# Own token half first, first gate product early, and early places for the weight stream

## The edit

The last down product and the second norm take the half with the own tokens (columns 256 to 511) first. TensorE then does all five key products of that half, Q, the first merge gate product, the transposes of Q, and only then the four key products of the past half. The values of the own half follow; those of the past half come behind the compression, and the second merge gate product is in two parts around the steps that the first one stood beside. The norm's high and low parts are each made by one instruction per tile, own tokens by VectorE; the low part of the value weights moves from GpSimd to VectorE. The stream gets four more places, used only at its beginning, and another order: the first gate's blocks come second. Ten blocks are loaded before any is used. After the first 26 blocks the rotation has 14 places, as before. Places 6 and 7 now wait for the values, since the high value weights lie there.

```diff
-STREAM = Q + [n for both in zip(CW1["k"], CW1["v"]) for n in both] + GM[0] + GM[1] + UP[0] + UP[1] + OUT + GU[0]
+STREAM = Q + GM[0] + [n for both in zip(CW1["k"], CW1["v"]) for n in both] + GM[1] + UP[0] + UP[1] + OUT + GU[0]
...
-PLACE, FREED_BY = list(range(8)) + [8, 9], [0] * 10
-for _u in range(len(STREAM)):
-    if _u == len(Q):
-        PLACE += [10, 11, 12, 13]
-        FREED_BY += [0] * 4
-    PLACE.append(PLACE[_u])
-    FREED_BY.append(_u + 1)
+PLACE_KB = (74, 82, 90, 98, 58, 66, 106, 114, 150, 182, 158, 190, 166, 174, 130, 138, 32, 40)
+PLACES = len(PLACE_KB)
+
+ADA_A, ADA_B, U_A, U_B = 14, 15, 16, 17
+PLACE = [ADA_A, 0, U_A, U_B, ADA_B, 1, 2, 3, 4, 5]
+FREED_BY = [0] * 10
+for _place in (ADA_A, 0, 1, 2, 3):
+    FREED_BY.append(PLACE.index(_place) + 1)
+    PLACE.append(_place)
+PLACE += [8, 9, 10, 11]
+FREED_BY += [0] * 4
+for _slot in (8, 9, 11):
+    FREED_BY.append(_slot + 1)
+    PLACE.append(PLACE[_slot])
+PLACE += [12, 13, 6, 7]
+FREED_BY += [0] * 4
+while len(PLACE) < len(STREAM):
+    _slot = len(PLACE) - SLOTS
+    FREED_BY.append(_slot + 1)
+    PLACE.append(PLACE[_slot])
...
-    k.vhi = at("v_w_hi", [P, DT, 3 * P], F32R, 130)
+    k.vhi = at("v_w_hi", [P, DT, 3 * P], F32R, 106)
...
+    k.u2h = [at(f"u2_hi_{name}", [P, DT, HT], F32R, kb) for name, kb in (("own", 16), ("past", 32))]
+    k.u2l = [at(f"u2_lo_{name}", [P, DT, HT], F32R, kb) for name, kb in (("own", 24), ("past", 40))]
...
+OWN_HALF, PAST_HALF = 0, 1
...
+    return slice(HT, T) if half == OWN_HALF else slice(0, HT)
...
+def norm_y(k, s, dve, t, half):
+
+    i = half * DT + t
+    if i >= 3:
+        dve.wait_ge(s.s_ul, i - 2)
+    k.nc.vector.scalar_tensor_tensor(s.y[i % 3][:, :], k.hT[:, t, tokens_of(half)], k.gain[:, 1, t:t + 1],
+                                     s.bc[half][:, 0:HT], ALU.mult, ALU.mult).then_inc(s.s_y, 1)
+
+
+def norm_high(k, s, act, t, half):
+
+    i = half * DT + t
+    act.wait_ge(s.s_y, i + 1)
+    k.nc.scalar.activation(k.u2h[half][:, t], s.y[i % 3][:, :], ACT.Identity,
+                           bias=k.mod[:, 3 * DT + t:3 * DT + t + 1]).then_inc(s.s_uh, 1)
+
+
+def norm_low(k, s, dve, t, half):
+
+    i = half * DT + t
+    dve.wait_ge(s.s_uh, i + 1)
+    k.nc.vector.scalar_tensor_tensor(k.u2l[half][:, t], s.y[i % 3][:, :], k.mod[:, 3 * DT + t:3 * DT + t + 1],
+                                     k.u2h[half][:, t].bitcast(F32), ALU.add, ALU.subtract).then_inc(s.s_ul, 1)
...
+        V_BANK = (7, 4, 7, 2)
+        V_ORDER = (2, 3, 0, 1)
+        K_BANK = (0, 1, 4, 5, 6)
+        KB = K_TILES.index("kb")
+        K_DONE = {"kb": 1, "kc": 2, "vc": 3, "ks": 4, "kw": 5}
...
+                def load_stream(i):
+
+                    j = PLACE[i]
+                    if FREED_BY[i]:
+                        sp.wait_ge(s_used, FREED_BY[i])
+                    elif j == ADA_A:
+                        sp.wait_ge(s_ada_used, len(ADA_ORDER))
+                    elif j == 0:
+                        sp.wait_ge(s_up[0], GROUPS)
+                    elif j == U_A:
+                        sp.wait_ge(s_up[1], GROUPS)
+                    elif j == 2:
+                        sp.wait_ge(s_dn_mm, DT * GLAST)
+                    elif j == 4:
+                        sp.wait_ge(s_dn_mm, DT * GROUPS + DT)
+                    elif j == 8:
+                        sp.wait_ge(s_k, KTS)
+                    elif j == 12:
+                        sp.wait_ge(s_v, QT)
+                    sp.dma_start(k.slot[j][:, :], a.stream[i]).then_inc(s_slot[j], 16)
...
+                    if g == GLAST:
+                        load_stream(0)
                     load_dn(g)
...
-                pool.wait_ge(s_v_hi, 1)
-                split_lo(G, k.vlo[:, :, :], k.vraw[:, :, :], k.vhi[:, :, :], s_v_lo)
-                for t in range(1, DT - 1):
-                    if t == 2:
-                        power2(0)
-                    norm_sum(k, n2, pool, G, t, 1)
-                power2(1)
-
-                pool.wait_ge(s_bank, DT * GROUPS + DT)
+                power2(OWN_HALF)
+                pool.wait_ge(s_bank, DT * GROUPS)
                 G.tensor_copy(k.ho[:, :, :], k.hT[:, :, OWN0:T]).then_inc(s_ho, 1)
-
-                for t in range(DT):
-                    pool.wait_ge(n2.s_u32, DT + t + 1)
-                    G.tensor_copy(k.uo[:, t], n2.u32[t % 3][:, OWN0:T]).then_inc(s_uo, 1)
+                power2(PAST_HALF)
...
+                for t in range(DT):
+                    norm_high(k, n2, act, t, OWN_HALF)
+                    if 1 <= t <= 4:
+                        square2(PAST_HALF, t - 1)
+                for t in range(4, DT):
+                    square2(PAST_HALF, t)
+                act.wait_ge(s_dn_mm, DT * GROUPS + DT)
+                split_hi(k, act, k.vhi[:, :, :], k.vraw[:, :, :], s_v_hi)
+                act.wait_ge(s_used, len(Q))
+                for t in range(DT):
+                    norm_high(k, n2, act, t, PAST_HALF)
...
+                values_out(0)
+                values_out(1)
...
+                def own_tokens(t):
+
+                    V.tensor_scalar(k.uo[:, t], n2.y[t % 3][:, HT - OWN:HT], k.mod[:, 3 * DT + t:3 * DT + t + 1], None,
+                                    ALU.add).then_inc(s_uo, 1)
                 for m in range(DT):
-                    add_last(0, m)
+                    add_last(OWN_HALF, m)
                     if m >= 2:
-                        norm_sum(k, n2, dve, V, m - 1, 0)
-                add_last(1, 0)
-                add_last(1, 1)
-                mean2(0)
+                        norm_sum(k, n2, dve, m - 1, OWN_HALF)
+                add_last(PAST_HALF, 0)
+                add_last(PAST_HALF, 1)
+                mean2(OWN_HALF)
                 for m in range(2, DT - 2):
-                    add_last(1, m)
+                    add_last(PAST_HALF, m)
                 dve.wait_ge(n2.s_bc, 1)
+                dve.wait_ge(s_mod, 4)
                 for t in range(DT):
-                    if t == DT - 1:
-                        mean2(1)
-                    xn2(0, t)
+                    if t >= 3:
+                        dve.wait_ge(s_uo, t - 2)
+                    norm_y(k, n2, dve, t, OWN_HALF)
                     if t < 2:
-                        add_last(1, DT - 2 + t)
+                        add_last(PAST_HALF, DT - 2 + t)
+                    dve.wait_ge(n2.s_y, t + 1)
+                    own_tokens(t)
                     if t:
-                        norm_low(k, n2, dve, V, t - 1, 0)
-                norm_low(k, n2, dve, V, DT - 1, 0)
+                        norm_low(k, n2, dve, t - 1, OWN_HALF)
+                norm_low(k, n2, dve, DT - 1, OWN_HALF)
+                for t in range(1, DT - 1):
+                    norm_sum(k, n2, dve, t, PAST_HALF)
+                mean2(PAST_HALF)
+                dve.wait_ge(s_uo, DT)
                 dve.wait_ge(n2.s_bc, 2)
                 for t in range(DT):
-                    xn2(1, t)
+                    norm_y(k, n2, dve, t, PAST_HALF)
                     if t:
-                        norm_low(k, n2, dve, V, t - 1, 1)
-                norm_low(k, n2, dve, V, DT - 1, 1)
+                        norm_low(k, n2, dve, t - 1, PAST_HALF)
+                norm_low(k, n2, dve, DT - 1, PAST_HALF)
+                dve.wait_ge(s_v_hi, 1)
+                split_lo(V, k.vlo[:, :, :], k.vraw[:, :, :], k.vhi[:, :, :], s_v_lo)
...
+                def keys_of(half, kt):
+
+                    tiles = [i for i in range(KTS) if half == OWN_HALF or i != KB]
+                    pe.wait_ge(n2.s_uh, half * DT + kt + 1)
+                    for i in tiles:
+                        if half == OWN_HALF and kt == 0 and i == KB:
+                            pe.wait_ge(s_bank, DT * GROUPS + DT - 1)
+                        keys(i, kt, half, (0, 1))
+                    pe.wait_ge(n2.s_ul, half * DT + kt + 1)
+                    for i in tiles:
+                        keys(i, kt, half, (2,))
...
+                pe.wait_ge(s_k_lo, KTS)
+                pe.wait_ge(s_bank, DT * GROUPS + DT - 2)
+                for kt in range(DT):
+                    keys_of(OWN_HALF, kt)
+
+                def past_sums():
+                    pe.wait_ge(s_bank, DT * GROUPS + DT)
+                    norm_tensor_sums(k, n2, pe, PAST_HALF)
                 pe.wait_ge(s_uo, DT)
-                project(bank[7], Q, u_own)
-
-                for kt in range(DT):
-                    keys(whole, kt, slice(SWA0, T))
-                pe.wait_ge(s_v_lo, 1)
-                token_values(0)
-                token_values(1)
-                pe.wait_ge(s_k_out, 3)
+                project(bank[3], Q, u_own, hook=past_sums)
+                norm_tensor_broadcast(k, n2, pe, PAST_HALF)
+                project(bank[7], GM[0], u_own)
                 pe.wait_ge(s_q_out, 1)
                 for m in range(REP):
-                    mm = nc.tensor.transpose(bank[6][:, m * P:(m + 1) * P], k.q[:, m * P:(m + 1) * P], k.idF[:, :])
```

(113 more changed lines are left out.)

110 lines of the change are left out of this document (34 added, 76 removed).

## The program it belongs to

```python
u = modulate(h, g_ffn1, sh1, sc1)
h = h + 0.5 * gt1 * (silu(u @ w1_gate) * (u @ w1_up)) @ w1_down      # D_FF = 2816
u = modulate(h, g_mix, sh2, sc2)                                     # rms_norm * (1 + scale) + shift
proj = u @ w_in      # queries, three NSA key/value pairs, sliding key/value pair, gates, merge gates
y_a = nsa(q, compressed blocks, selected, window)    # compression: an MLP over blocks of 32 tokens
y_b = sliding_window_with_sinks(q_s, kv_b)
h = h + gt2 * ((sigmoid(gate_a) * (y_a @ w_up_a) + sigmoid(gate_b) * (y_b @ w_up_b)) @ w_out)
u = modulate(h, g_ffn2, sh3, sc3)
h = h + 0.5 * gt3 * (silu(u @ w2_gate) * (u @ w2_up)) @ w2_down
return rms_norm(h, g_final)
```

## Where the time went without the edit

| | |
|---|---|
| timed runs, median of 3 | 613.23 us |
| the profiled execution's own time | 610.72 us |
| its span, slowest core (core 1) | 608.8 us, granted clock 0.931 |
| the other cores' spans | 580.0 to 602.0 us |
| TensorE busy | 575.6 us (95%) |
| VectorE busy / ScalarE busy | 328.7 / 178.9 us |
| stream: issues, KB each, first and last issue | 57, 1024.0 KB, 387.9 and 565.8 us |
| end of the last product of the first feed-forward block | 412.0 us |

### Its profile

One profiled execution on the slowest core, in us unless ns is written; L12 is line 12 of the kernel. 1 busy time (PEld: TensorE's weight loads), 2 busy tenths in 40 slices (PEclk: granted clock), 3 DMA queues, 4 the chain that ended last, 5 costly groups with the idle time before them and its releaser, 6 DMA issues.

```text
span 608.8 us, 6812 instructions; the slowest of 8 cores (580.0 to 608.8 us)
## 1 busy us (share of the span) xinstructions
PE 575.6 (95%) x2780; PEld 429.0 (70%) x2780; DVE 328.7 (54%) x529; ACT 178.9 (29%) x276; POOL 22.9 (4%) x30
## 2 busy tenths in 40 slices
PE   5799999999999999999999999999999999799875
PEld 4788888888888878878788888899787543233232
DVE  2798792687656576675766677575614621200001
ACT  4232631112122222222222253337415770110001
POOL 0100000000000000000000000152200000100001
PEclk9788888888889999999999999999999999799987
DMA  8999629535494877728291723333499999999991
GB/s 240 331 331 326 229 86 297 214 84 192 170 298 134 264 223 231 251 100 265 90 325 69 277 69 129 147 139 140 132 312 336 339 339 342 335 326 342 340 361 37
DMA packets 28433, 139.90 MB, mean 230 GB/s; under 512 B 4337, under 2 KB 4721, under 8 KB 18418
## 3 DMA queue, kind: packets, MB, share of 16 engines
q1 hardware_dynamic: 28114, 139.35, 68.9%
q10 hardware_dynamic: 288, 0.12, 0.1%
HBM read 139.19 MB, written 0.26 MB: 229 GB/s over the span
## 4 chain that ended last, share of the span: by engine, by line
PE 76%; DMA 12%; DVE 5%; ACT 4%; issue 2%; POOL 0%; SPq 0%; POOLq 0%; DVEq 0%; ACTq 0%
PE bank L1192 29%; PE bank L1211 15%; PE bank L1335 11%; PE bank L1269 8%; DMA stream_slot<-in_stream 5%; DMA f_raw_gu<-in_gu 5%; PE bank L1300 4%; PE bank L1328 2%; PE bank L1229 2%; DMA hT<-in_xT 2%; ACT f_hi_gu L353 1%; PE bank L1440 1%; DVE minus_max L1087 1%; DVE h_own L1147 1%; PE bank L1409 0%
## 5 line engine op out<-in xcount | busy, mean ns | idle before, releaser
L1192 PE MATMUL bank<-u_hi,f_lo_gu 128*128 128x512 f32 x288 | 116.3, 404 | 0.0
L1192 PE MATMUL bank<-u_lo,f_hi_gu 128*128 128x512 f32 x288 | 116.2, 404 | 0.0
L1192 PE MATMUL bank<-u_hi,f_hi_gu 128*128 128x512 f32 x288 | 116.2, 404 | 0.0
L906 DVE SCALAR_TENSOR_TENSOR hT<-bank,gate,hT 128x512 f32<-128x512 f32 x80 | 57.8, 748 | 31.3 <-PE bank L1211 31.3
L1335 PE MATMUL bank<-stream_slot,u_own 128*64 128x512 f32 (+1 forms) x288 | 64.9, 598 | 6.1 <-DMA stream_slot<-in_stream 5.1
L1192 PEld LDWEIGHTS bank<-u_lo,f_hi_gu 128*128 128x128 f32 x288 | 57.0, 198 | 11.8
L1192 PEld LDWEIGHTS bank<-u_hi,f_hi_gu 128*128 128x128 f32 x288 | 57.0, 198 | 11.8
L1192 PEld LDWEIGHTS bank<-u_hi,f_lo_gu 128*128 128x128 f32 x288 | 57.0, 198 | 11.6
L1211 PE MATMUL bank<-f_hid_hi,f_hi_dn 128*128 128x512 f32 x144 | 57.9, 402 | 2.4 <-DVE hT L906 2.3
L1211 PE MATMUL bank<-f_hid_hi,f_lo_dn 128*128 128x512 f32 x144 | 57.5, 399 | 0.0
L1211 PE MATMUL bank<-f_hid_lo,f_hi_dn 128*128 128x512 f32 x144 | 57.4, 399 | 0.0
(11 more groups left out here) (225 smaller groups left out, 787.9 us busy)
## 6 DMA issues: line engine op xcount, KB each, us to landing
stream_slot<-in_stream SPq DMA_DIRECT2D x57, 1024.0 KB, 16.7
ada_ring<-in_w_ada SPq DMA_DIRECT2D x36, 512.0 KB, 11.8
ada_extra<-in_w_ada SPq DMA_DIRECT2D x36, 512.0 KB, 13.0
f_raw_gu<-in_gu SPq DMA_DIRECT2D x18, 1024.0 KB, 8.2
f_raw_dn<-in_dn SPq DMA_DIRECT2D x18, 512.0 KB, 5.7
f_raw_first<-in_gu_first SPq DMA_DIRECT2D x8, 512.0 KB, 17.4
hT<-in_xT SPq DMA_DIRECT2D x4, 512.0 KB, 9.9
k_w_raw<-in_wk SPq DMA_DIRECT2D x1, 1536.0 KB, 12.7
```

The lines of the kernel that those rows point to most:

```text
L906: V.scalar_tensor_tensor(k.hT[:, m], bank[4 + m % 4][:, :], k.gate[:, 0, m:m + 1], k.hT[:, m], ALU.mult, ALU.add).then_inc(s_bank, 1)
L1192: mm = M(out, w, x, start=(kt == 0 and j == 0), stop=(kt == DT - 1 and j == 2))
```

## Timing with the edit

The kernel now needs 1.0% more time.

The changed kernel takes 618.46 us (median; 617.78 to 635.78, 4 runs) against 612.86 us (4 runs) before: a ratio of 1.010, 95% interval 1.007 to 1.013. It is slower, by less than 2%. The forecast was 608 us.

The account below looks back on a forecast made before the run. TensorE bounds the kernel up to about 464 us, the weight stream from about 440 us on. Early blocks' lead, mostly lost to later up products, ends the stream at about 592 instead of 597.0 us: 5 us less, 608 us, range 601 to 614.

Parts of the forecast that it names:

- TensorE's last stage: Second feed-forward block: 33 blocks in some 59 us from about 530, ending at 589 us, just inside the stream's end.
- the places do run out: Weight stream after the early places: rotation of 14 places again, block 30 waiting for the first up product, near 508.7 us.
- The sum: Timing count to the kernel's end: stream ends at about 592 us, 5 us before the 597.0 of the kernel before.
- the 27 blocks that are then left: End of the weight stream, from block 30: 27 blocks at 3.1 us each end at about 592 us.
- The lead: Early weight blocks: ten instead of six landed at about 418 us, fifteen instead of nine at 447 us.
- The step that failed: Behind the attention: up products start near 507 instead of 503.5 us, which costs most of the lead.
- the first scores: Start of the attention: about 1.3 us later, +7.0 for the first gate product, -5.8 for the moved values.
- the second scores: In the attention: delayed by compression and the moved values, and the softmax chain with them; no size given.
- the strongest way to the other side: Attention slips 8 us or more behind moved value copies; stream restarts at 515, time about 616 us; slower had chance 0.12.
- The margin of 3 us at the end: Kernel's end: TensorE's last stage ends at 589 us, just inside the stream's end at about 592 us.

## Looking back

### Why the prediction was wrong

**The side was wrong: 608 us was forecast, 618.46 measured, a ratio of 1.010 (1.007 to 1.013).** The main cause is the place of the first gate product. In the kernel before it filled a wait of TensorE in the attention. The new order puts it ahead of all scores, where it covers a new wait: from the end of the past half's norm broadcast to the past half's keys 7.7 us go by, the copy and transposes of Q included. So it holds up the scores and is missing in the attention. From the start of the last down product to the start of the up products TensorE does the same 768 matmuls in both kernels, but it is idle for 6.5 us (core 6) where it was idle for 1.8, the clock falls behind that idle time, and the distance grew from 104.3 us to 111.2 to 114.2 us. With the gate product back in the attention and, in the same kernel, Q copied out ahead of the past half's norm the distance was 107.0 to 108.7 us with 3.5 us of idle time, and the kernel took 615.79 us against 612.73 before (1.005): by the ratios, which come from two chips, about half of the loss is gone. With the gate put back alone, 7.1 us of idle TensorE stood in its old place ahead of the past keys, and the kernel was slower than the changed one (641.74 against 636.21 us on one chip, and 630.6 against 625.5 us on the slowest of the four cores that had the higher clock there).

**What was right.** The kernel's end does follow from the stream and from TensorE's last stage, and the places do run out: the queue was idle from 508 to 512 us, until the first up product freed one. The sum had the 27 blocks that are then left at 3.1 us each, 84 us. On a core at full clock they took 87.6 us, from the first issue at 508.8 to the last landing at 596.4 us: 4.9 us until the first had landed, then 3.2 us each. That is most of the 4.4 us by which the stream ended later there than the sum had it (592). The lead was smaller than counted as well: at 447 us 13 blocks had landed on core 6 and not 15, against 9 before.

**The step that failed: the start of the up products.** The sum put them 3.5 us later than before, at 507 us. On the slowest core they came at 510.7, and counted from the last down product 8.3 us late. The sum went by TensorE's products, +7.0 for the gate and -5.8 for the moved values, and had the first scores 1.3 us later; they came 3 us later, as TensorE also waited for other engines ahead of them (1.09 us just before). It then let the compression and the moved values delay the second scores, and yet put the up products only 3.5 us late. The second scores came 9.1 us late, and only 0.8 us of that was made up before the up products: behind the second scores the attention is a chain of VectorE and ScalarE steps with TensorE's products in its gaps. Nor was it the moved values: in the kernel before, too, all values stand ahead of the second scores, and put back ahead of the first scores the moved ones left the distance at 110.0 to 112.7 us, no better than with TensorE merely kept busy (110.6). What stood new ahead of the second scores was the gate product's 7.0 us and some 2 us of waiting and small steps. The wait that the new half order makes, with ScalarE's copy of Q behind eight steps of the past half's norm, was not in the sum at all.

The prediction named a slip of the attention by 8 us or more, for about 616 us, as the strongest way to the other side. The size of the slip came true (8.3 us), but not its reason, the copies of the moved values in the queues: with those copies moved ahead the distance was 110.0 to 112.7 us.

**A term that was missing: the clock in the gaps.** With its gate product gone, TensorE was busy for only 1.35 of 4 us ahead of the sliding branch's transposes, and the granted clock then fell to 0.50. The value products behind it took 7.73 us instead of 5.20. With matmuls of no use put into those waits they took 5.20 us again, and the distance was 110.6 us. That is some 2 us of the 8.3. 0.50 is the lower of TensorE's two levels, 1.2 GHz. The kernel before has such a dip too, for 3.4 us, but on 3 of the 24 cores of its three traces, where the distance is 105.9 or 106.0 us; the changed kernel has one on all 16 of its two.

**The margin of 3 us at the end was too thin.** The last stage was counted with 59 us from 530, to end at 589, just inside the stream. On the slowest core it started at 533.2 and ended at 607.1, 74 us, at a granted clock of 0.81: one chunk of gate and up products took 12.76 us where a core at full clock has 10.45. On such a core TensorE ends last; on a core at full clock the stream ends last, and 3 to 4 us of the stream's lead are taken off the late start. Four cores at 0.81 had spans of 613.3 to 616.8 us, four at 1.00 had 607.8 to 612.4. But TensorE's pace alone is not the cause: with nearly half of that stage's gate and up work left out, about a third of the stage, the kernel, with its last stage at full clock, still took 616.37 us against 610.69 before.

**What stays open.** Whether the change brings on the 0.81 in the last stage. Three traces of the kernel before show its last stage at full clock, but none of them is of an execution in which all cores ran a part of the first block at 0.81, as in the changed kernel's. In timed runs on another chip the slowest cores of the kernel before had mean clocks of 0.90 to 0.91, where a trace with 0.81 only in the first block has 0.93. That speaks for the 0.81 coming to both kernels there; no trace shows it. What a lighter last stage is worth at 0.81 was not seen, as both of its traces had that stage at full clock. The copy of Q was not moved ahead in a kernel that keeps the gate product early, so what that edit would give alone is not known. Of the 2.7 us by which the distance is still longer with the gate back and Q copied first (107.0 against 104.3 us), 1.7 are idle time, 1.1 of them just ahead of the first scores, and 1.0 are busy time; why was not tested.

The Trainium skill, "TensorE: Matmul & The Clock Gate", Part 1, knows a third state beside the two levels, a current limit at 13/16 of the full clock, or 0.81, and says that it takes the whole die. The level agrees with these traces; the extent does not, as within one die cores 0 and 1 ran the last stage at 0.81 and cores 2 and 3 at 1.00. By that page's figure alone a chunk of 10.45 us would take 12.9 us, an estimate; the trace has 12.76.

### What to carry to other kernels

When an order is changed to start something sooner, list what each product of TensorE covers where it stands, not only how long it is: a product used as cover for a new wait is missing where it filled an old one. Look too at the order of each engine's own steps for a short copy that stands behind a long chain. With the gate product out of the way, one 0.6 us copy of ScalarE behind eight norm steps held TensorE for 7.1 us; with the copy ahead of them the two waits there came to 0.5 us (traces from two chips). And a transfer lead is worth only what the places can hold: four more early blocks, some 12 us of transfer, left 3 to 4 us, as the queue ran dry later.

### What the runs showed that was not expected

- The clock of 0.81 comes by pairs of cores. In one execution of the kernel before, cores 2, 3, 6 and 7 ran from about 29 to 189 us, a part of the first block, at 0.81 and the others at about 1.00, and their spans were 600.5 to 608.4 against 583.8 to 591.4 us. The metric takes the slowest pair, so one pair at that clock sets the time, and a saving that only the other cores see is worth nothing.
- Chips differ more than the change: the same kernel before took 610.7, 612.7 and 627.1 us (medians) on three of them. The changed kernel was 1.0% over it on one chip. On another it was 1.5% over it, but 0.8% by the slowest of the four cores with the higher clock. Only ratios within one chip can be compared.
